# A first block's output projection as fp32r pieces with x1 in token order, and the first expert half ahead of the second gather half

**Trace summary.** One profiled execution on the slowest core, in us unless ns is written; L12 is line 12 of the kernel. 1 busy time (PEld: TensorE's weight loads), 2 busy tenths in 40 slices (PEclk: granted clock), 3 DMA queues, 4 the chain that ended last, 5 costly groups with the idle time before them and its releaser, 6 DMA issues.

```text
span 1600.2 us, 22779 instructions
## 1 busy us (share of the span) xinstructions
PE 1551.4 (97%) x9570; PEld 932.3 (58%) x9570; DVE 573.4 (36%) x1102; ACT 450.0 (28%) x899; POOL 30.1 (2%) x41
## 2 busy tenths in 40 slices
PE   6999999999999999999999999999999999999998
PEld 4886774333334344444433433333399998899986
DVE  3858432111111111111211111102166567768774
ACT  3437421011101101101101101101154556565653
POOL 0210000000000000000000000000010100000000
PEclk9999999999999999999999999999999999999999
DMA  9517689999999999999999999999984633535430
GB/s 386 223 53 317 254 335 414 387 430 428 432 432 432 431 430 431 432 431 429 431 431 430 432 429 430 430 432 419 425 276 158 198 144 121 197 146 195 174 132 27
DMA packets 31550, 526.71 MB, mean 329 GB/s; under 512 B 3571, under 2 KB 4723, under 8 KB 7108
## 3 DMA queue, kind: packets, MB, share of 16 engines
q1 hardware_dynamic: 29840, 520.52, 77.9%
q0 software_dynamic: 1024, 3.15, 1.0%
q10 hardware_dynamic: 596, 1.71, 0.3%
HBM read 524.28 MB, written 1.08 MB: 328 GB/s over the span
## 4 chain that ended last, share of the span: by engine, by line
PE 74%; DMA 17%; DVE 6%; ACT 2%; issue 1%; SPq 0%; POOL 0%; ACTq 0%; DVEq 0%; POOLq 0%
PE ps L715 72%; DMA ring<-in_w_down 15%; DMA ring<-in_first 2%; PE ps L862 1%; DVE ring_r L1945 1%; DVE ring_r L2301 1%; PE ps L1069 1%; PE ps L1062 0%; DVE mx L2063 0%; ACT w_high L1725 0%; PE ps L1297 0%; DVE arena L2013 0%; DVE arena L2012 0%; ACT w_high L1486 0%; DVE arena L2023 0%
## 5 line engine op out<-in xcount | busy, mean ns | idle before, releaser
L715 PE MATMUL ps<-ring,arena 128*64 128x512 f32 (+1 forms) x3840 | 708.9, 533 | 16.8 <-DMA ring<-in_w_down 10.4
L715 PEld LDWEIGHTS ps<-ring,arena 128*64 128x64 f32 (+1 forms) x3840 | 235.8, 132 | 433.0 <-issue 407.1
L715 PE MATMUL ps<-arena 128*128 128x128 f32 (+8 forms) x1732 | 301.8, 407 | 5.7 <-DVE arena L2191 1.7
L715 PE MATMUL ps<-arena_r,w_high 128*128 128x256 f32 x1552 | 283.8, 285 | 1.0 <-DVE arena L2401 1.0
L715 PEld LDWEIGHTS ps<-arena 128*128 128x128 f32 (+3 forms) x1732 | 174.1, 176 | 133.3 <-issue 123.5
L715 PEld LDWEIGHTS ps<-arena_r,w_high 128*128 128x128 f32 x1552 | 242.2, 192 | 5.7 <-issue 3.0
L2211 DVE TENSOR_SCALAR arena<-ps 128x512 f32<-128x512 f32 x32 | 22.1, 692 | 566.7 <-PE ps L715 566.7
L715 PE MATMUL ps<-arena_r,ring_r 128*128 128x256 f32 x776 | 219.6, 283 | 0.0
L2301 DVE TENSOR_TENSOR ring_r<-ring,w_high 128x1024 fp32r<-128x1024 f32 x132 | 156.9, 1221 | 86.4 <-ACT w_high L1725 86.3
L715 PEld LDWEIGHTS ps<-arena_r,ring_r 128*128 128x128 f32 x776 | 148.8, 192 | 0.0
L1725 ACT ACTIVATE w_high<-ring 128x1024 fp32r<-128x1024 f32 x132 | 133.8, 1052 | 31.2 <-PE ps L715 31.2
(11 more groups left out here) (229 smaller groups left out, 1075.6 us busy)
## 6 DMA issues: line engine op xcount, KB each, us to landing
ring<-in_w_gate_up SPq DMA_DIRECT2D x57, 4096.0 KB, 19.3
ring<-in_w_down SPq DMA_DIRECT2D x27, 4096.0 KB, 18.0
ring<-in_second SPq DMA_DIRECT2D x32, 2048.0 KB, 7.6
ring<-in_first SPq DMA_DIRECT2D x17, 2048.0 KB, 14.5
ring<-in_w_gate_up SPq DMA_DIRECT2D x28, 1024.0 KB, 9.5
ring<-in_w_down SPq DMA_DIRECT2D x20, 1024.0 KB, 15.9
arena<-in_memory SPq DMA_DIRECT2D x4, 1024.0 KB, 8.6
ring<-in_first SPq DMA_DIRECT2D x4, 512.0 KB, 11.4
```

The lines of the kernel that those rows point to most:

```text
L715: return nc.tensor.matmul(out_, lhsT, rhs, start=start, stop=stop, **kw)
```

**Starting point.**

- median of three runs: 1604.32 us
- the profiled execution, its time: 1602.27 us
- its span: 1600.2 us
- PE busy: 1551.4 us (97%)
- weight load, DVE, ACT busy: 932.3, 573.4, 450.0 us
- granted TensorE clock: 0.997
- high part of a split, ACT L1725, 128x1024: x132, 1052 ns each
- low part, DVE L2301, 128x1024: x132, 1221 ns each
- 4 MB of w_gate_up, issue to landing: median 19.3 us
- HBM read: 524.28 MB, 328 GB/s over the span

**Computes.**

```python
x = x + g1 * (jnp.concatenate([ya, yb], axis=-1) @ w_out[l])          # x1
hx2 = modulate(rmsnorm(x, norm2_g[l]), sh2, sc2)
logits = (x2d @ w_r + b_r).astype(jnp.float32)                         # moe
top_v, top_i = lax.top_k(logits, TOP_K)
...
h = xb @ w_gu[e] + b_gu[e]
a = g * jax.nn.sigmoid(SWIGLU_ALPHA * g) * (lin + 1.0)
return a @ w_dn[e] + b_dn[e]
...
x = x + rmsnorm_2(merged @ w_out[l], norm_mix_post[l])                 # second block
h = rmsnorm_2(x, norm_ffn_pre[l])
u = causal_depthwise_conv(h @ w_ffn_up[l], ffn_conv_w[l], ffn_conv_b[l])
y = (jax.nn.gelu(u_gate, approximate=True) * u_val) @ w_ffn_down[l]
x = x + rmsnorm_2(y, norm_ffn_post[l])
```

**Modification.** The output projection's weights are split into high and low fp32r parts by ScalarE and VectorE in four pieces of 128x1024 for each half `u`; the attention's outputs are split as well. The product is made in token order (tokens as the stationary side, 512 columns at a time, three matmuls a chunk). The gate g1 goes through DRAM and comes back as a row in all partitions; x comes in a second time in token order. x1 is made in four pieces (`PIECES`); each is turned by four transposes, copied, and multiplied by the router's weights; its squares are summed by ScalarE with an accumulator; the choice of experts is made for each `t` by itself. Of the gather, the first half of the features now stands in two banks, and ScalarE copies two of its four chunks and VectorE the other two; the first expert's first gate/up half follows at once, and the second half of the gather after it. In the second block, the last rows of the output and of the down projection are done in three turns (t 0; t 1 left half; t 1 right half), and squares, scaling and addition of t 1 go by halves of 512. Waits of the loads change with it: the loads of the output projection's halves stand behind the attention's steps, two 1 MB loads of memory weights ahead of them.

```diff
+        PIECES = ((0, 0), (1, 0), (0, 1), (1, 1))
...
+                if u == U_OUT:
+                    sp.wait_ge(sc_mm, N_DA)
+                    sp.dma_start(x1_tm, io["x_tm"]).then_inc(x1_in, 16)
+                    sp.wait_ge(proj_mm, len(JOBS))
+                    for i in range(2):
+                        load_memory(i)
+                    sp.wait_ge(g1_set, 1)
+                    sp.dma_start(gate_1.ap().rearrange("(p n) -> p n", p=P), g1_col[:]).then_inc(scratch_out, 16)
+                if u == U_OUT + 1:
+                    sp.wait_ge(scratch_out, 32)
+                    sp.wait_ge(sc_mm, N_AT)
+                    sp.dma_start(g1_flat, bass.AP(gate_1, 0, [[0, P], [1, D]])).then_inc(x1_in, 16)
                 load(u, unit_dst(SLOT_1[u], src), src)
...
-            for n in range(4):
-                u = U_OUT + n // 2
-                w = slot(SLOT_1[u], KC)
-                pe.wait_ge(slot_full[SLOT_1[u]], filled(u))
+
+            def out_rows(u, i, t):
+
+                w_hi, w_lo = out_w_hi[i], out_lo(u, i, ring_r)
+                pe.wait_ge(w_lo_set, N_PARTS1 + 4 * u + i + 1)
+                tok = slice(P * t, P * t + P)
+                for j in range(2):
+                    k = 2 * OUT_ORDER[i] + j
+                    low = y_lo[k // 4][:, k % 4, tok]
+                    for x_, w, first, last in ((y_hi[:, k, tok], w_hi, i + j == 0, False), (low, w_hi, False, False),
+                                               (y_hi[:, k, tok], w_lo, False, i + j == 4)):
+                        done_ = mm(ps[:, 4 + 2 * t + u, :], x_, w[:, j], first, last, skip_group_check=True)
+                return done_
+
+            def turn_piece(n):
+
+                pe.wait_ge(x1_set, n + 1)
                 if n >= 2:
-                    pe.wait_ge(x1_set, 2 * (n - 1))
-                if n == 1:
+                    pe.wait_ge(x1t_set, n - 1)
+                for k in range(4):
+                    last = nc.tensor.transpose(ps[:, n % 2, P * k:P * k + P], x1_piece(n)[:, P * k:P * k + P], ident)
+                last.then_inc(x1t_mm, 1)
+
+            def log_rows(t, u):
+
+                pe.wait_ge(x1t_set, PIECES.index((t, u)) + 1)
+                for k in range(4 * u, 4 * u + 4):
+                    last = mm(ps[:, 3 - t, 0:N_EXPERTS], x1T[:, k, P * t:P * t + P], w_scaled[:, k, :], k == 0, k == KC - 1)
+                if u:
+                    last.then_inc(log_mm, 1)
+
+            def residual(n):
+
+                t, u = PIECES[n]
+                mm(ps[:, 4 + 2 * t + u, :], ident, x1_piece(n), True, False, skip_group_check=True)
+
+            for i in range(4):
+                pe.wait_ge(y_lo_set, N_AT - N_DA if i < 2 else N_AT - N_DA + 2)
+                for t in range(TT):
+                    last = out_rows(0, i, t)
+                last.then_inc(out_mm, 1)
+                if i == 2:
                     pe.wait_ge(router_set, 1)
                     mm(ps[:, 2, 0:N_EXPERTS], ones[:], w_shift[:, 0, :], True, True).then_inc(consts_mm, 1)
-                for c in range(2):
-                    m = 2 * (n % 2) + c
-                    for k in (4, 5, 6, 7, 0, 1, 2, 3):
-                        if n == 0 and k == 0:
-                            pe.wait_ge(pt_set, len(TURNS))
-                        last = mm(ps[:, n % 2, T * c:T * c + T], w[:, k, P * m:P * m + P], yT[:, k, :],
-                                  k == 4, k == 3)
-                last.then_inc(out_mm, 1)
-            for k in range(KC):
-                pe.wait_ge(x1_set, k + 1)
-                for t in range(TT):
-                    mm(ps[:, 3, 32 * t:32 * t + 32], xT[:, k, P * t:P * t + P], w_scaled[:, k, :], k == 0 and t == 0, False,
-                       skip_group_check=True)
-            pe.wait_ge(sq_used, KC * NORM2 + KC - 1)
-            for t in range(TT):
-                last = mm(ps[:, 3, 64 + t:65 + t], nrm[:, 1, P * t:P * t + P], ones[:, 0:1], False, t == TT - 1,
-                          skip_group_check=True)
-            last.then_inc(log_mm, 1)
-
-            pe.wait_ge(x1_set, KC)
-            for t in range(TT):
-                for k in range(KC):
-                    last = mm(ps[:, 4 + 2 * t + k // 4, P * (k % 4):P * (k % 4) + P], xT[:, k, P * t:P * t + P], ident,
-                              k % 4 == 0, False, skip_group_check=True)
-                last.then_inc(x1_mm, 1)
-
-            pe.wait_ge(chosen_set, 1)
+            out_rows(1, 0, 0)
+            out_rows(1, 1, 0)
+            pe.wait_ge(ada_col, 12)
+            turn_piece(0)
+            out_rows(1, 2, 0)
+            turn_piece(1)
+            out_rows(1, 3, 0).then_inc(out_mm, 1)
+            log_rows(0, 0)
+            out_rows(1, 0, 1)
+            out_rows(1, 1, 1)
+            turn_piece(2)
+            pe.wait_ge(router_set, 2)
+            log_rows(1, 0)
+            out_rows(1, 2, 1)
+            log_rows(0, 1)
+            out_rows(1, 3, 1).then_inc(out_mm, 1)
+            turn_piece(3)
+            residual(0)
+            log_rows(1, 1)
+            residual(1)
+            residual(2)
+
+            pe.wait_ge(chosen_set, TT)
...
+            def gather(half, width, bank=2, split=False):
 
                 for c in range(4):
+                    if split and c == 2:
+                        bank = 1
...
+                gather(0, 2 * SLOTS, split=True)
+                gathered(0, False)
+                pe.wait_ge(x_half_set, 1)
+                filled_pair(0, 1)
+                gate_up(0, 0, 0, signal=True, opens=True)
                 pe.wait_ge(most_set, 1)
                 gather(1, 2 * SLOTS, 3)
-                gathered(0, False)
-                filled_pair(0, 1)
-                gate_up(0, 0, 0, signal=True, opens=True)
...
+            IN_TURN = [(0, (0, 1)), (1, (0,)), (1, (1,))]
...
+            for t, parts in IN_TURN:
                 for k in range(KC - OUT_TAIL, KC):
                     n = 2 * J_OUT + k
...
-                    last = token_rows(n, t, 4 + 2 * t, x_hi, merged_lo, k, False, k == KC - 1)
-                    if t:
+                    last = token_rows(n, t, 4 + 2 * t, x_hi, merged_lo, k, False, k == KC - 1, parts)
+                    if (t, parts) == IN_TURN[-1]:
                         last.then_inc(part_mm, 1)
...
+            def out_hi(u, i):
+
+                act.wait_ge(slot_full[SLOT_1[U_OUT + u]], filled(U_OUT + u))
+                if u:
+                    act.wait_ge(out_mm, i + 1)
+                elif i < 2:
+                    act.wait_ge(pv_mm, N_DA)
+                else:
+                    act.wait_ge(pt_mm, turn("p", N_AT - 1, 1) + 1)
...
+            def x1_square(n):
+
+                t, u = PIECES[n]
+                act.wait_ge(x1_set, n + 1)
+                done_ = n + min(n, 2)
+                if n:
+                    act.wait_ge(x1_sums, done_)
+                A(unread_1, x1_piece(n), ACT.Square, accum_out=sums_2[:, u, t:t + 1]).then_inc(x1_sums, 1)
+                act.wait_ge(x1_sums, done_ + 1)
+                if u == 0:
+                    A(eps_2[:, t:t + 1], sums_2[:, 0, t:t + 1], ACT.Identity, bias=eps[:, 0:1], scale=1.0 / D).then_inc(x1_sums, 1)
+                else:
+                    act.wait_ge(x1_sums, 4)
+                    A(roots_2[:, t:t + 1], sums_2[:, 1, t:t + 1], ACT.Sqrt, bias=eps_2[:, t:t + 1],
+                      scale=1.0 / D).then_inc(root_set, 1)
+
+            def x1_turned(n):
+
+                act.wait_ge(x1t_mm, n + 1)
+                A(turned_piece(n), ps[:, n % 2, :].rearrange("p (a b) -> p a b", a=4), ACT.Copy).then_inc(x1t_set, 1)
+
+            out_hi(1, 0)
+            out_hi(1, 1)
+            x1_square(0)
+            out_hi(1, 2)
+            x1_turned(0)
+            out_hi(1, 3)
+            x1_square(1)
+            x1_turned(1)
+            x1_square(2)
+            x1_turned(2)
+            x1_square(3)
...
+                    copy_gather(half, half + 1, 2 * SLOTS, 2 + half, 2 + 2 * half)
...
+            act.wait_ge(mo_mm, 1)
+            square_tm("post", SUMS_POST, banks_tm(4), sums_post[:, 0:1], scale=0.5)
+            root_tm(SUMS_POST + 1, sums_post, roots_post, 0, 0, twice=1)
+            act.wait_ge(mo_mm, 2)
+            square_half("post", SUMS_POST + 1, 0, 0, ps[:, 6, :], sums_post, scale=0.5, twice=1)
+            act.wait_ge(part_mm, 2 * J_OUT + KC)
+            square_half("post", SUMS_POST + 3, 0, 1, ps[:, 7, :], sums_post, scale=0.5)
...
+            def split_out(u, i):
+
+                dve.wait_ge(w_hi_set, N_PARTS1 + 4 * u + i + 1)
+                V.tensor_tensor(out_lo(u, i, ring_r), out_lo(u, i, ring), out_w_hi[i].bitcast(F32),
+                                ALU.subtract).then_inc(w_lo_set, 1)
...
+            def x1_rows(n):
+
+                t, u = PIECES[n]
+                dve.wait_ge(out_mm, (4, 4, 5, 6)[n])
+                link(V.tensor_tensor(x1_step[n % 2].rearrange("p (k n) -> p k n", k=4),
```

(171 more changed lines are left out.)

214 lines of the change are left out of this document (116 added, 98 removed).

**Predicted.** TensorE and the expert weight stream were taken to set the pace. About 5 us from earlier first expert matmuls plus 1.5 and 2 us from split norms made 8.5 us less: 1595.8 us, range 1590.5 to 1601.0.

**Outcome.** About level: a run takes 0.24% more time than it did.

The changed kernel takes 1606.9 us (median of 20 runs, 1604.44 to 1609.27); the kernel before, in 20 runs beside it, 1602.7 us. The ratio is 1.0024, with a 95% interval of 1.0018 to 1.0031. A gain of 8.5 us was forecast; the change costs 4 us by the ratio.

What follows compares the result with a forecast made beforehand.

Steps and rivals of the forecast that it cites:

- the splitting of the weights into a high and a low part: Output projection: ScalarE's 1.05 us and VectorE's 1.22 us a part hide behind TensorE's 2.7 us.
- a VectorE stall in these steps: Last attention steps and around the pieces: new VectorE work stalls TensorE, experts start 4 us later, 1608 us; slower 0.04.
- The projection itself: Output projection: 96 fp32r matmuls take 21.8 us, plus about 3.5 and 0.3 between them; ends about 2 us earlier.
- The tail: Projection's end to the gather: half the logits and transposes go, a serial chain comes; 9 us, 1.4 less.
- The first gate/up ahead of the second gather half: Before the first expert matmul: only half the gather (2.7 us) and two copies stand ahead; 1.6 us less.
- the weight stream: Expert stage: first matmuls on expert 0's weights release the weight DMA, so bringing them forward moves everything behind equally; about 5 us.
- The split norms: Two pauses after the experts: working on one half while the other is multiplied gives about 1.5 us and 2 us.
- The pause after the second block's output projection: Between the two long matmul chains after the experts: a 7.2 us pause, shortened by about 1.5 us.
- From the last matmul to the end of the span: End of the kernel: 7.5 us before, to shorten by about 2 us through the split norm.

**Why the prediction was wrong.**

**The main cause: one weight split in VectorE's queue, ahead of 0.16 us of work that TensorE needed.** The forecast took the splitting of the weights into a high and a low part as hidden, because 1.05 us on ScalarE and 1.22 us on VectorE are less than the 2.7 us that TensorE spends on a piece. That holds for their throughput; their place in the queue was not looked at. In the changed kernel VectorE sat 5.67 us at the low part of the first weight piece, waiting for ScalarE's high part. The modulation columns stood behind it, and TensorE, which waited 3.4 us for them, began the projection at 192.89 in place of 189.11 us. With that split alone moved behind the columns the kernel took 1602.31 us, a ratio of 0.9999 to the kernel before, where the changed kernel has 1.0024: 4.0 us, as much as the whole measured loss. In the traces this move takes 4.9 us out of the steps ahead of the projection, 3.4 us of wait and the low clock behind it. "Perfetto Trace Analysis" of the Trainium skill, section "Tensor Engine Instruction (MATMUL, LD_WEIGHTS)", says that ScalarE, VectorE and GpSimd work strictly first in, first out; the trace agrees for VectorE. The forecast did name a VectorE stall in these steps as the way to the slower side, at 1608 us, and gave it a chance of 0.04. That is what happened: the first stop on this path is 4 us long, and the time is 1606.9 us. The kernel's text has the call of the split ahead of that of the columns.

This stall alone doesn't make the miss. The forecast is 8.5 us less, the traces show 5.0 us more, 13.5 us between them. The later start of the projection has 3.8 of them (+4.16 less 0.38 us by which the trace is ahead before it), the projection 2.8 (2 us less was forecast), the tail 3.6, the order of the gather 1.3 and the norms 2.4; the experts gave back 0.3.

**The projection itself: the rate was right, the stretch was not.** 96 fp32r matmuls were forecast at 0.227 us each; three take 0.68 us. But the projection with all that stands in it lasted 28.8 us, not the 25.6 that the terms of the forecast add up to, and 28.0 before. A wait of 2.07 us was missing: ScalarE's and VectorE's queues held two more pieces of weights behind the square and the first pieces of x1. With these pieces ahead, and the first split behind the columns, the wait fell to 0.35 us, and the time by another 2.4 us, to 1599.19 us (ratio 0.9984). Of the remaining 1.1 us, 0.7 lie at the seven places where fp32r matmuls begin behind transposes, logits or the constants: the first three take some 0.78 us there in place of 0.68. (What the forecast counted as 128 fp32 matmuls of 0.219 us before are 64, each of them two instructions in the trace; the 28.0 us stand.)

**The tail was forecast 1.4 us shorter and came 2.2 us longer.** The tail, from the projection's end to the gather, is 12.5 us (10.3 before). The serial chain has a wait of 2.3 us for the last piece of x1, whose two VectorE steps take 1.06 and 0.69 us. Behind that wait TensorE's granted clock fell to 0.50, which is 1.2 GHz, and the logits, residuals and rank matmuls ran at that level until about 231.8 us. In traces where the clock stayed at 1.00 there, the stretch from the third piece of logits to the gather is 12.3 us; with the low clock it is 14.9 us. So 2.6 us of the tail are clock, by the traces. In the times this is less sure. The changed kernel with the wait filled by five matmuls whose result nobody reads gave 1.0018 in place of 1.0024, which the intervals don't separate. The variant with the longest low stretch (10 us; with both queue orders changed as above, and one residual matmul moved behind the rank matmuls) went with the same five from 1.0002 to 0.9986. And the low clock doesn't always follow: with the old gather order put back, the trace has the same 2.33 us wait and stays at 1.00. "TensorE: Matmul & The Clock Gate" of the Trainium skill, section "Part 1: The HAM clock gate", says that the throttled state is the default and that activity releases it; the trace agrees in that each low stretch stands behind a wait of TensorE.

**The first gate/up ahead of the second gather half moved work and saved none.** The forecast counted 1.6 us: the first expert matmul would come that much sooner behind the gather's start, and the weight stream, which it releases, would carry this through the experts. The first expert matmul did come 2.4 us sooner, 2.92 us behind the gather's start and no longer 5.36 us. But the second gate/up needs the second gather half all the same. It starts 14.11 us behind the gather's start; with the old order put back in the changed kernel it was 12.80 us, since the wait of 0.9 us for the copies is then covered by matmuls. The time fell by 1.4 us with the old order, to a ratio of 1.0015; the intervals overlap, so the times show that nothing was gained, and only the trace shows the cost. From the second gate/up to the last down half of the experts it is 908.6 us before, 908.4 changed, and 907.9 to 908.8 in the eight variants: the experts keep their length from there on, whether the first unit began 9.06 us ahead of the second or 11.19. The page's digit 9 says that the weight stream is busy, not that an earlier start of it is kept.

**The split norms gave 1.1 us, not 3.5.** The pause after the second block's output projection was read as 7.2 us, the gap between two long pieces of the chain. The chain's piece ended at 1394.8 us because it went on there by way of ScalarE, while TensorE multiplied until 1397.3 us. What was left was 4.6 us, and is 4.3 us now. In both kernels TensorE spends it on ten fp32 matmuls whose result nobody reads. In the changed kernel these rows stand there:

```profile
1403.50 4.48 PE L767 MATMUL ps<-small 128*128 128x256 f32 x20
1406.86 0.28 DVE L2673 TENSOR_SCALAR arena<-small,roots_ffn 128x128 f32<-128x128 f32 x1
1407.81 4.21 PE L767 MATMUL ps<-arena 128*128 128x128 f32 x32
```

The step that the next matmuls need ends at 1407.14 us, and they start 0.67 us later, without a wait; before, it was 0.14 us. So it is the filling, sized for the longer norm, that ends the stretch now, and about 0.5 us of the shorter norm stay unused. That is an estimate from these rows; no run has fewer of those matmuls. From the last matmul to the end of the span it went from 7.5 to 6.6 us, where 2 us less was forecast.

The sum of the profiled executions: 6.4 us late at the second gate/up, 0.3 us made up in the experts, 1.1 us behind them: 5.0 us.

**What to carry to other kernels.**

Work that hides by its throughput can still stop an engine by its place: before counting an addition as free, read what stands behind it in the same queue, and when its input comes. Bringing a consumer forward pays only if the next one, too, comes earlier; follow the second unit, not the first. Matmuls that fill a wait are sized for it; when the wait gets shorter, count them again. A gap between two pieces of the chain is not an engine's pause; the timeline of the engine is.

**What the runs showed of the hardware.**

Moving one fp32 matmul of 512 columns from ahead of the rank matmuls to behind them made the kernel 2.9 us slower (ratio 0.9984 to 1.0002, intervals just touching), without a longer wait: in the traces the low stretch of the granted clock grew from some 3 to 10 us, and its mean over eleven executions fell from 0.9970 to 0.9955. The two levels were 0.50 and 1.00, and the length of a low stretch was not the same behind the same wait. Behind the 3.4 us wait for the columns, the loss was 1.7 us in the changed kernel's trace and 3.4 us in that of the same kernel with five idle matmuls in the tail, far behind this place. Behind the same 2.07 us wait in the projection the clock stayed at 1.00 in the changed kernel; with the weight split moved behind the columns it was 0.57 on average over the next 4 us. Behind the 2.33 us wait in the tail it was 0.57 over 8 us in the changed kernel and 1.00 with the second gather half put back ahead. The shortest wait with a low stretch behind it was 1.13 us, for the choice of experts, in the variant with nine idle matmuls. What sets the length stays open.
